# Two transposing stages and a merge of branches folded into the head of an output projection

## What was changed

The three stages ahead of the output projection are gone, and their work is in its stage. TensorE turns four prompt tiles into banks 4 to 7 and the branches into banks 1 to 3 before unit 0, and the sample tile's two parts after unit 0. The five tiles of the recurrent group are copied by ScalarE instead of VectorE; VectorE merges the branches, with a signal to TensorE, before it takes unit 0. Each step of the memory path stands one unit later: `turn_memory` after units 2 and 3, `keys_values` after 4 and 5, the key squares on VectorE after unit 6 and the key factors after 7.

```diff
-        def sample_merge(l):
...
-        def turn_stage(stage, l, tiles, srcs, dst, scale=1.0, act_first=None):
...
             @block.tensor
             def _(pe):
+                def turn_mix(t, bank):
+                    for k in range(4):
+                        ins = nc.tensor.transpose(ps[:, bank, k * P:k * P + P], z[:, t, ZO + P * k:ZO + P * k + P], ident)
+                    ins.then_inc(mix_tp, 1)
+
+                def turn_branches():
+                    for r in range(3):
+                        for hg in range(HG):
+                            ins = nc.tensor.transpose(ps[0:NS, 1 + r, hg * P:hg * P + P], oT[:, r, hg, :], ident)
+                        ins.then_inc(own_tp, 1)
+
+                def turn_samples():
+                    pe.wait_ge(mix_in, 1)
+                    turn_mix(TP, 4)
+                    pe.wait_ge(mix_in, 2)
+                    pe.wait_ge(own_done, TAKEN["merged"])
+                    for k in range(4):
+                        ins = nc.tensor.transpose(ps[:, 5, k * P:k * P + P], z[:, TP, ZQ + P * k:ZQ + P * k + P], ident)
+                    ins.then_inc(own_tp, 1)
+
                 def turn_memory(t):
                     pe.wait_ge(rows_ok, t + 1)
+                    if t == 0:
+                        pe.wait_ge(mix_in, TT)
+                        pe.wait_ge(own_done, TAKEN["rows"])
...
+                for t in range(TP):
+                    turn_mix(t, 4 + t)
+                turn_branches()
                 for i, (load, mms, _, _, _) in enumerate(units):
                     if load:
                         arrived(pe, load)
+                    if i < TT:
+                        pe.wait_ge(mix_in, i + 1)
+                    if 1 <= i < 4:
+                        pe.wait_ge(own_done, i)
+                    if i == TP:
+                        pe.wait_ge(own_done, TAKEN["rows"])
                     if i >= 4:
                         pe.wait_ge(ev, i - 3)
                     products(mms, ps[:, i % 4, :]).then_inc(prod, 1)
-                    if i in (1, 2):
-                        turn_memory(i - 1)
-                    if i in (3, 4):
-                        keys_values(i - 3)
+                    if i == 0:
+                        turn_samples()
+                    if i in (2, 3):
+                        turn_memory(i - 2)
+                    if i in (4, 5):
+                        keys_values(i - 4)
...
             @block.scalar
             def _(act):
+                load_gain(act, l, 2)
+                act.dma_start(memx, din["mem"]).then_inc(mem_ld, 16)
+                act.wait_ge(kv_st, 16 * KV_STORES)
+                link = act_chain(act)
+                for t in range(TT):
+                    act.wait_ge(mix_tp, t + 1)
+                    nc.scalar.copy(hT[:, 4:8, t * P:t * P + P],
+                                   ps[:, 4 + t % 4, :].rearrange("p (k t) -> p k t", k=4)).then_inc(mix_in, 1)
                 act.wait_ge(mem_ld, 16)
...
             @block.vector
...
+                for r in range(3):
+                    dve.wait_ge(own_tp, r + 1)
+                    src = ps[0:NS, 1 + r, :].rearrange("p (h d) -> p h d", h=HEADS)
+                    gt = zg[:, :, r:r + 1].to_broadcast([NS, HEADS, HD])
+                    nc.vector.tensor_tensor(tmp if r else out, src, gt, ALU.mult).then_inc(own_done, 1)
+                    dve.wait_ge(own_done, r + 1)
+                    if r == 1:
+                        link(nc.vector.tensor_tensor(out, out, tmp, ALU.add))
+                nc.vector.tensor_tensor(out, out, tmp, ALU.add).then_inc(own_done, 1)
+                dve.wait_ge(own_tp, 4)
+                nc.vector.tensor_copy(hT[:, 0:4, SEQ:], ps[:, 5, :].rearrange("p (k t) -> p k t", k=4)).then_inc(own_done, 1)
                 for i, u in enumerate(units):
-                    if i == 0:
+                    if i == 1:
                         dve.wait_ge(ssq, MT)
                         nc.vector.tensor_scalar(stat[:, 2:4], stat[:, 0:2], 1.0 / D, EPS, ALU.mult, ALU.add).then_inc(msq_ok, 1)
                         rows(0)
                         rows(1)
...
-                    if i == 5:
+                    if i == 6:
                         dve.wait_ge(kv_ok, MT)
                         head_squares_at(link, keys, 40, msq[:, 0:512]).then_inc(sq_ok, 1)
-                    if i == 6:
+                    if i == 7:
                         dve.wait_ge(kn, 1)
                         head_factors(link, keys, pr("xk"), 0).then_inc(kn_ok, 1)
...
             attention(l)
-            sample_merge(l)
-
-            turn_stage("mix", l, TT, lambda t: [z[:, t, ZO + P * k:ZO + P * k + P] for k in range(4)], hT[:, 4:8, :])
-            turn_stage("mixs", l, 1, lambda t: [z[:, TP, ZQ + P * k:ZQ + P * k + P] for k in range(4)],
-                       hT[:, 0:4, SEQ:])
             held, first = new_group()
```

More of the change, by code:

```diff
@@ L2818, in output_projection @@
             turned = lambda t, h: ps[:, 4 + h, :].rearrange("p (k m) -> p k m", k=4)
+            mix_tp, mix_in, own_tp, own_done = [sem(f"mix_{n}") for n in
+                ("turned", "copied", "samples_turned", "samples_taken")]
+            TAKEN = {"merged": 4, "rows": 5}
             block = new_stage()
@@ L2865, in _ @@
             def _(act):
+                load_gain(act, l, 2)
[6 more added lines that the diff above has]
+                                   ps[:, 4 + t % 4, :].rearrange("p (k t) -> p k t", k=4)).then_inc(mix_in, 1)
                 act.wait_ge(mem_ld, 16)
-                link = act_chain(act)
                 for t in range(MT):
@@ L2906, in rows @@
                                                    in1=gain[:, :], op0=ALU.mult, op1=ALU.mult).then_inc(rows_ok, 1)
+                zg = z[0:NS, TP, ZG:ZG + 24].rearrange("p (h r) -> p h r", r=3)
+                out = z[0:NS, TP, ZQ:ZQ + 512].rearrange("p (h d) -> p h d", h=HEADS)
+                tmp = qkf[0:NS, 1024:1536].rearrange("p (h d) -> p h d", h=HEADS)
+                for r in range(3):
[9 more added lines that the diff above has]
+                nc.vector.tensor_copy(hT[:, 0:4, SEQ:], ps[:, 5, :].rearrange("p (k t) -> p k t", k=4)).then_inc(own_done, 1)
                 for i, u in enumerate(units):
-                    if i == 0:
+                    if i == 1:
                         dve.wait_ge(ssq, MT)
@@ L2912, in _ @@
                         rows(1)
-                    if i in (2, 3):
-                        t = i - 2
+                    if i in (3, 4):
+                        t = i - 3
                         dve.wait_ge(tp, t + 1)
```

## The program it belongs to

```python
# attention group: three branches (compressed, selected, window), gated per head
o = g[..., 0:1] * o_c + g[..., 1:2] * o_s + g[..., 2:3] * o_w
...
# output projection of both groups, 1024 -> 1024
xp = xp + jnp.concatenate([a_p, b_p], axis=-1) @ w_out[l]
xs = xs + jnp.concatenate([a_s, b_s], axis=-1) @ w_out[l]
# keys and values of the memory (256 rows of 1024)
mkv_p = memory_kv(mem_prompt, norm_mem_g[l], xa_wkv[l], xa_kn_g[l])
xp = xp + cross_attn(rms_norm(xp, norm_xa_g[l]), mkv_p, xa_wq[l], xa_qn_g[l], xa_wo[l])
...
def memory_kv(mem, g, wkv, kn_g):
    z = (rms_norm(mem, g) @ wkv).reshape(B, M, 2, XA_HEADS, XA_HD)
    return jnp.stack([rms_norm(z[:, :, 0], kn_g), z[:, :, 1]], axis=2)
```

## Baseline

| | |
|---|---|
| time, median of 3 runs | 2382.4 us (2373.74 to 2383.13) |
| the profiled execution's own time, its span | 2392.09 us, 2390.6 us |
| TensorE (PE) busy | 2174.9 us, 91% |
| VectorE (DVE), ScalarE (ACT) busy | 1257.4 us (53%), 553.0 us (23%) |
| mean granted clock of TensorE | 0.936 |
| head of the output projection in layer 0 | 596.98 to 610.10 us: PE busy 7.36, granted clock 0.54 |
| head of the output projection in layer 1 | 1785.15 to 1798.13 us: PE busy 7.22, granted clock 0.61 |

### Its profile

The page is one execution under the profiler, slowest core; times in us unless marked ns, Lnnn a source line. Parts: engine busy times, 40 slices in busy tenths (PEclk is TensorE's granted clock), DMA queues, the critical chain, the costliest instruction groups (busy, mean ns, idle before and its releaser), DMA issues. The chain is left out here.

```text
span 2390.6 us, 33639 instructions
## 1 busy us (share of the span) xinstructions
PE 2174.9 (91%) x11172; PEld 1541.1 (64%) x11172; DVE 1257.4 (53%) x2807; ACT 553.0 (23%) x1326; POOL 209.1 (9%) x405
## 2 busy tenths in 40 slices
PE   7999986878988999999989998868879889999998
PEld 5644765555454888888866447655554548888887
DVE  3554664556256555536434556645562565455454
ACT  2221313444024111100012214134531231110001
POOL 2332000221000000000023310003200000000000
PEclk9999988788898999999989999887889889999999
DMA  7545335254221121221255443342551211122122
GB/s 287 155 122 173 92 111 172 68 169 175 116 91 71 66 76 71 100 92 71 74 204 154 121 161 106 119 150 74 169 219 68 88 71 71 71 106 86 71 77 94
DMA packets 82370, 276.95 MB, mean 116 GB/s; under 512 B 14249, under 2 KB 40426, under 8 KB 67122
## 3 DMA queue, kind: packets, MB, share of 16 engines
q1 hardware_dynamic: 55826, 198.71, 23.9%
q0 software_dynamic: 14592, 58.75, 7.8%
q10 hardware_dynamic: 11808, 17.56, 2.1%
HBM read 260.28 MB, written 56.57 MB: 133 GB/s over the span
## 5 line engine op out<-in xcount | busy, mean ns | idle before, releaser
L410 PE MATMUL ps<-ring,hT 128*128 128x512 f32 (+5 forms) x1152 | 372.2, 552 | 12.6 <-ACT hT L551 6.9
L410 PEld LDWEIGHTS ps<-ring,hT 128*128 128x128 f32 (+1 forms) x1152 | 177.3, 175 | 193.9 <-issue 171.2
L2464 PE MATMUL ps<-hT,ring 128*128 128x272 f32 x1024 | 245.4, 398 | 1.8 <-DVEq L254 1.8
L2464 PEld LDWEIGHTS ps<-hT,ring 128*128 128x128 f32 x1024 | 197.7, 193 | 43.5 <-issue 1.3
L849 PE MATMUL ps<-ring 128*128 128x256 f32 (+2 forms) x768 | 204.3, 416 | 4.4 <-ACTq L254 2.5
L297 POOL DMA_DIRECT2D staged_pages<-in_cx x256 | 124.9, 488 | 924.3 <-issue 924.3
L849 PEld LDWEIGHTS ps<-ring 128*128 128x128 f32 x768 | 150.8, 203 | 40.5 <-issue 10.1
L2610 PE MATMUL ps<-ring,arena 128*128 128x256 f32 x640 | 148.3, 380 | 2.2 <-DVEq L254 2.2
L2610 PEld LDWEIGHTS ps<-ring,arena 128*128 128x128 f32 x640 | 121.5, 190 | 20.8 <-issue 4.6
L2464 PE MATMUL ps<-arena,ring 128*128 128x272 f32 x512 | 122.7, 393 | 3.5 <-DVE arena L2525 3.5
L280 POOL DMA_DIRECT2D ring<-in_kx x128 | 68.7, 536 | 565.5 <-issue 548.5
(11 more groups left out here) (433 smaller groups left out, 3217.9 us busy)
## 6 DMA issues: line engine op xcount, KB each, us to landing
ring<-in_wst SPq DMA_DIRECT2D x52, 2048.0 KB, 8.5
staged_pages<-in_cx POOLq DMA_DIRECT2D x256, 128.0 KB, 2.3
ring<-in_kx SPq DMA_DIRECT2D x128, 64.0 KB, 1.9
ring<-in_kx POOLq DMA_DIRECT2D x128, 64.0 KB, 2.1
ring<-in_mkv SPq DMA_DIRECT2D x4, 2048.0 KB, 8.2
out_win_s<-in_win SPq DMA_DIRECT2D x16, 508.0 KB, 10.1
ring<-in_ahead SPq DMA_DIRECT2D x3, 2048.0 KB, 7.5
ring<-in_cT SPq DMA_DIRECT2D x8, 512.0 KB, 3.6
```

Source lines behind the costliest of these rows:

```text
L410: ins = nc.tensor.matmul(bank[rows, 0:n], a, b, start=(m < groups), stop=(m >= len(mms) - groups))
L2464: ins = nc.tensor.matmul(bank(s, m), w[:, k, :], b[:, k, :], start=(k == 0), stop=(k == 3))
```

## Timing with the edit

The edit saved 0.77% of the run time.

The changed kernel took 2361.4 us (median of four executions, 2360.10 to 2365.16), the kernel before 2382.8 us in the same comparison (four, 2373.74 to 2385.37): a ratio of 0.9923, 95% interval 0.9899 to 0.9947. That is 21.4 us less, where 14 had been forecast.

What follows compares the result with a forecast made beforehand. TensorE was taken to set the pace, busy 91% of the span. Saving 6.6 us per layer, 13.2 in all, plus the clock made about 14 us: 2368.5 us, 8 times in 10 between 2359 and 2378.

Steps and rivals of the forecast that it cites:

- 28 transpositions in 5.4 us, eight later in 1.0, so 6.6 us per layer: Output projection's head: only 28 transpositions precede the first product, eight follow unit 0; 13.1 - 5.4 - 1.0 = 6.6 us saved per layer.
- About 2 us won in layer 0 by the clock, up to 1 us lost in layer 1: First products of each layer: gapless TensorE work raises the clock soon; some 2 us won in layer 0, up to 1 lost in layer 1.
- The merge, three stage meetings and copies as what TensorE waits for: Output projection's head: TensorE waits for five VectorE merge steps, three meetings, last tile's copies; 13.1 and 13.0 us to first product.
- The memory path has room, one microsecond of slack: Key squares moved behind the next eviction: first token tile ready at 1857.7, before its turn at 1858.99; small stall possible.
- The way to a slower time, products at the low level through three units: Output projection's products: a 6.9 us unit doubles, 20 us a layer lost, time about 2410; slower given 0.06.

## Review

### Why the prediction was right, and what it mis-sized

The forecast was 2368.5 us, 14 us less than before; the change took 21.4 us off (2382.8 to 2361.4) when it was first measured, and 16.3 (2384.5 to 2368.2) when it was measured again.

- **Main cause.** In the head of each layer's output projection, from its first transposition (or turn) to its first product, TensorE waited for the samples' merge and for each transposing stage's copies: 3.86 + 0.92 + 0.98 us per layer in the trace of the kernel before. The change leaves it no wait there. From the head's start to the first product it went from 13.12 and 12.98 us to 4.75 and 4.70, and from the head's start to the turn of the next stage's first tile (the first normed turn) from 76.45 and 73.85 us to 66.41 in both layers: 17.5 us. Of these 11.5 us are the waits; 6.0 us are the same transpositions and first products running at a higher granted clock. With TensorE merely kept busy in the old waits, the kernel before won 4.4 us in these stretches (its median went from 2384.2 to 2377.2 us), so most of the gain needs the new order.
- **28 transpositions in 5.4 us, eight later in 1.0, so 6.6 us per layer.** Right in kind, somewhat small. The terms as written come to 6.7 us, in layer 1 to 6.6. Measured: 4.75 and 4.70 us, then 0.87, so 7.5 and 7.4 us saved. Each of the two prices in the 5.4 was off, in opposite directions. The sixteen prompt turns were priced at 3.6 us from turns that all ran at the low level, and took 2.87 and 2.35; the twelve branch turns were priced at 1.77 us from a row most of whose turns started 0.11 us apart, against 0.21 at the low level, and took 2.24 and 2.77. The new head, with no wait in it, ran partly at either level (mean granted clock 0.64 and 0.65, before 0.54 and 0.61).
- **About 2 us won in layer 0 by the clock, up to 1 us lost in layer 1.** The first half held: the first eight products of layer 0 went from 6.14 to 3.60 us, 2.5 us. The loss in layer 1 did not come (3.67 before, 3.65 after). Layer 1 won 7.4 us, where 5.6 to 6.6 had been forecast; both layers together won 17.5, where the terms give 14.
- **The merge, three stage meetings and copies as what TensorE waits for.** The merge and the copies, yes; the meetings hardly. With the merge put back on TensorE's path alone, the stretch from head to first normed turn got 3.1 to 3.2 us longer in each layer, 6.3 us in all, although the median, 2367.5 us, does not set that run apart from the changed kernel (2361.4 and 2368.2). With three empty meetings added in each layer the wait ahead of the head grew by 0.65 us, 0.22 a meeting, and the time not measurably (2368.2 us both). The copies were not put back alone: their share rests on the waits of 0.92 and 0.98 us in the trace of the kernel before.
- **The memory path has room, one microsecond of slack.** Right: the first normed tile was ready 1.26 us ahead of its turn. That the memory path stands one unit later is inert: with its turns, products and key steps back at their old units, head to first normed turn was 66.42 us against 66.41.
- **The way to a slower time, products at the low level through three units.** It did not occur: the products ran at a granted clock of 1.00 in both layers.
- **What is left between 17.5 us and the measured 21.4 and 16.3** fits TensorE's clock in stages that the change does not touch; this is shown for the profiles and argued for the medians. The stretch ahead of the head, identical code, took 164.5 us in a profile of the kernel before, and 161.0 and 164.5 us in two profiles of the same changed kernel, at mean granted clocks of 0.83, 0.86 and 0.83. The first comparison caught executions of the changed kernel at clocks of 0.945 to 0.952, the second at 0.943 to 0.949. The Trainium skill's page "TensorE: Matmul & The Clock Gate" (section "What's actually happening") says that the same kernel can show different numbers of matmuls at the slow clock from run to run; these two profiles agree (0.86 and 0.83 in the same stretch). What decides it in one execution was not tried. So the number owes something to chance: the first median lies 7 us below the forecast, of which 3.3 us are the mis-sized terms above, and the second lies on it.

### What to carry to other kernels

Look for short stages in which the pacing engine works in bursts and waits for data of a side path between them: move the side path's work (here the 32 sample rows' merge) behind the first big unit of work that does not need it. The copies went to an engine that is idle there, which was not measured by itself. The meetings between stages cost little; what costs time is that at each of them TensorE waits for a side chain to run to its end. And when the time of one kernel moves by several microseconds between executions, compare stretches of the trace between two fixed instructions: 66.41 us against 76.45 was plain where medians of four executions, up to 12 us apart at their ends, were not.

### What the runs showed of the hardware

- A meeting of three engines that have nothing left to do costs 0.22 us (TensorE's wait was 2.79 us with three more of them, against 2.14).
- Unchanged stages ran at another mean granted clock from one profile to the next (0.83 and 0.86 in the stretch ahead of the head, the same kernel), and whole executions of the kernel before went from 0.937 (2390.0 us) to 0.949 (2371.0 us).
- Keeping TensorE busy with idle transpositions raised the granted clock in the heads from 0.54 and 0.61 to 0.85 and 0.84 (windows of that kernel, below), and still layer 1 began its products at the low level (5.37 us for the first eight, 3.67 before). Filling waits moves the low stretch; it need not remove it.

```profile
595.50:607.00 11.50, 8.77 (x61) 7.81 (x61) 7.16 (x11) 0.00 (x0) 0.00 (x0) 0.85 0.95 400
1776.00:1787.00 11.00, 8.77 (x60) 7.89 (x60) 7.16 (x11) 0.00 (x0) 0.00 (x0) 0.84 0.98 416
1787.00:1793.00 6.00, 5.94 (x10) 2.60 (x11) 0.34 (x2) 3.79 (x6) 0.00 (x0) 0.72 0.05 19
```
